# Late expert rows: adds cut into column quarters, four dots moved ahead, the final norm row in another room

**Trace summary.** How to read it: one execution, slowest core, us unless ns; L and a number is a source line. 1 busy time by engine, 2 the same in 40 slices (tenths; PEclk the granted TensorE clock), 3 DMA queues, 4 the chain that set the end, 5 groups by cost and what they waited for, 6 DMA issues and landing times.

```text
span 2199.3 us, 24157 instructions
## 1 busy us (share of the span) xinstructions
PE 1657.9 (75%) x9551; PEld 1444.3 (66%) x9551; DVE 1593.4 (72%) x1830; ACT 817.4 (37%) x1131; POOL 766.4 (35%) x490
## 2 busy tenths in 40 slices
PE   8979999999999997001000134389999999999997
PEld 7859977999998797001000033378887888888885
DVE  5424435433465577999999999866788888888887
ACT  4323335343333432000000397964434333444443
POOL 0301200000000003666666667402455455554552
PEclk9989987999999999555555555589999999999999
DMA  7475540455566555989989889707999999999995
GB/s 251 158 260 176 172 134 1 136 190 174 189 216 226 171 172 194 416 347 353 364 350 356 347 354 389 310 22 288 365 380 428 406 394 393 388 388 400 396 395 224
DMA packets 142649, 619.83 MB, mean 282 GB/s; under 512 B 9680, under 2 KB 20192, under 8 KB 84464
## 3 DMA queue, kind: packets, MB, share of 16 engines
q0 software_dynamic: 46352, 336.11, 38.7%
q1 hardware_dynamic: 93712, 280.05, 35.0%
q10 hardware_dynamic: 2512, 2.75, 0.4%
HBM read 616.77 MB, written 2.10 MB: 281 GB/s over the span
## 4 chain that ended last, share of the span: by engine, by line
PE 65%; DVE 26%; ACT 5%; DMA 2%; issue 1%; POOL 0%; SPq 0%; DVEq 0%; ACTq 0%
PE psum L572 63%; DVE down_rows L1895 16%; DVE u_lo L1987 1%; ACT oh L1424 1%; DVE xres L1999 1%; ACT u_hi L1462 1%; DMA raw<-in_w_in_dram 1%; DVE late_rows L1895 1%; ACT oh L1432 1%; ACT W L1437 1%; DVE w_lo L1557 1%; PE psum L789 0%; DMA down_rows<-in_peer_expert_down_dram,eidx 0%; DVE onehot L1852 0%; DVE onehot L1849 0%
## 5 line engine op out<-in xcount | busy, mean ns | idle before, releaser
L1058 POOL DMA_INDIRECT down_rows<-in_peer_expert_down_dram,eidx x192 | 365.0, 1901 | 788.3 <-DVE w_lo L1557 597.6
L1557 DVE TENSOR_TENSOR w_lo<-raw,w_hi 128x2048 fp32r<-128x2048 f32 x124 | 285.5, 2303 | 365.2 <-ACT w_hi L1141 365.0
L1895 DVE CUSTOM_DVE_ANT_0 down_rows<-down_rows,xn 128x2048 f32<-128x2048 f32 x192 | 429.2, 2287 | 10.3 <-DMA down_rows<-in_peer_expert_down_dram,eidx 8.9
L572 PE MATMUL psum<-u_hi,c_hi 128*128 128x512 f32 x1024 | 400.8, 391 | 12.4 <-DVE u_lo L1987 9.1
L572 PE MATMUL psum<-u_lo,c_hi 128*128 128x512 f32 x1024 | 399.6, 390 | 0.0
L572 PE MATMUL psum<-u_hi,c_lo 128*128 128x512 f32 x1024 | 399.4, 390 | 0.0
L1141 ACT CAST w_hi<-raw 128x2048 fp32r<-128x2048 f32 x124 | 236.1, 1904 | 435.2 <-PE psum L572 406.7
L1987 DVE TENSOR_TENSOR u_lo<-u_raw,u_hi 128x2048 fp32r<-128x2048 f32 x128 | 298.1, 2329 | 125.7 <-ACT u_hi L1462 125.5
L572 PE MATMUL psum<-act_hi,w_hi 128*128 128x256 f32 x1088 | 310.7, 286 | 8.5 <-DVE w_lo L1557 8.5
L572 PE MATMUL psum<-act_lo,w_hi 128*128 128x256 f32 x1088 | 309.2, 284 | 0.0
L572 PE MATMUL psum<-act_hi,w_lo 128*128 128x256 f32 x1088 | 309.2, 284 | 0.0
(11 more groups left out here) (287 smaller groups left out, 2432.1 us busy)
## 6 DMA issues: line engine op xcount, KB each, us to landing
u_raw<-in_peer_expert_up_dram SPq DMA_DIRECT2D x128, 1024.0 KB
raw<-in_w_in_dram SPq DMA_DIRECT2D x76, 1024.0 KB, 5.0
raw<-in_w_out_dram SPq DMA_DIRECT2D x16, 1024.0 KB, 5.1
raw<-in_peer_w_query_dram SPq DMA_DIRECT2D x16, 1024.0 KB, 5.0
raw<-in_w_up_nsa_dram SPq DMA_DIRECT2D x8, 1024.0 KB, 5.0
raw<-in_w_up_fox_dram SPq DMA_DIRECT2D x8, 1024.0 KB, 5.0
raw<-in_k_cmp_w_dram SPq DMA_DIRECT2D x4, 1024.0 KB, 5.2
raw<-in_v_cmp_w_dram SPq DMA_DIRECT2D x4, 1024.0 KB, 8.2
```

The costliest lines, as they stand in the source:

```text
L572: return nc.tensor.matmul(*a, skip_group_check=True, **k)
L1058: nc.gpsimd.indirect_dma_start(rows[:], None, table, bass.IndirectOffsetOnAxis(ap=eidx[:, half, slot:slot + 1], axis=0)).then_inc(landed, 16)
L1557: tt(w_lo[:, p % 2], raw[:, p], f32(w_hi[:, p % 2]), ALU.subtract).then_inc(lo_done, 1)
L1895: return V.tensor_tensor_reduce(out=rows[:], in0=rows[:], in1=xn[:, half, :], scale=1.0, scalar=0.0, op0=ALU.mult, op1=ALU.add, accum_out=out)
```

**Timings so far.**

| what | value |
|---|---|
| median of 3 runs | 2196.9 us (2195.3 to 2197.76) |
| profiled execution | 2201.09 us, span 2199.3 us |
| PE / DVE / ACT / POOL busy | 1657.9 / 1593.4 / 817.4 / 766.4 us |
| u_lo, 128 of 128x2048 (DVE) | 298.1 us busy, mean 2329 ns |
| u_hi, 128 (ACT) | 244.1 us busy, mean 1907 ns |
| c_lo, 128 (POOL) | 184.1 us busy, mean 1438 ns |
| row dots of the dense rows, 192 (DVE) | 429.2 us busy, mean 2287 ns |
| PE waiting for u_lo, from 1590 us on | 9.1 us |
| DMA from 1650 to 2150 us | 399 GB/s, busy share 0.99 |

**Task.**

```python
def chunk(args):                      # C = 128 tokens, HK = 128 experts each
    xi, ei, gi = args
    u = expert_down[ei]
    a = jax.nn.gelu(jnp.einsum('cd,ced->ce', xi, u)).astype(jnp.float32)
    w = (a * gi).astype(xi.dtype)
    return jnp.einsum('ce,ced->cd', w, expert_up[ei])
...
x = x + peer(rms_norm(x, norm_ffn_gain[l]), ...)
return rms_norm(x, norm_final_gain)
```

**Change tried.** The late dots are one per chunk, in chunks 1, 3, ... 15 and 17 to 68; there are 60 of them now, and the other four (`pre_dot`) are done within `weights(1)`, ahead of the pair spreading, from the ring of dense rows. The 64 adds are cut into 256 column quarters, spread evenly over the chunks 69 to 127, four or five in a chunk; a run of quarters of one row is one instruction. The idle products ahead of each batch of pairs are three instead of four. `final_row` is at 26 KB instead of 10 KB and is loaded beside the fourth last chunk. `residual()` stands before `final(0)`.

```diff
--- before.py
+++ after.py
@@ -136,9 +136,11 @@
 LATE_FREE = (16, 16, 32, 32, 0)
 LATE_EARLY = (1, 3, 5, 7, 9, 11, 13, 15)
 LATE_C0 = 17
-LATE_TWICE = 12
 LATE_A = 32
-IDLE = 4
+IDLE = 3
+PRE = 4
+LATE_ADD = 69
+QUARTER = D // 4
 BT = 4
 NB = P // BT
 PAIRS = P // 2
@@ -200,7 +202,7 @@
         keysT = at("keysT", [P, 2 * PEER_H, NKEYS], 106)
         keys = at("keys", [P, 2, PEER_H, HD], 114)
         ffn_row = at("ffn_row", [P, D], 122)
-        final_row = at("final_row", [P, D], 10)
+        final_row = at("final_row", [P, D], 26)
 
         qn = at("qn", [P, HALVES, NSA_H, HD], 138)
         qnT = at("qnT", [P, NSA_H, SEQ], 146)
@@ -471,14 +473,24 @@
         def last_unit(hs):
             return hs if hs < FOX_H else FOX_H + 2 * (hs - FOX_H) + 1
 
-        late_step = list(LATE_EARLY)
-        for i in range(LATE_C0, NKEYS):
-            late_step += [i, i] if (i - LATE_C0) % LATE_TWICE == LATE_TWICE - 1 else [i]
-        late_step = late_step[:2 * LATE]
-        assert len(late_step) == 2 * LATE
+        late_pieces = {i: [] for i in range(NKEYS)}
+        dot_steps = list(LATE_EARLY) + list(range(LATE_C0, LATE_ADD))
+        assert len(dot_steps) == LATE - PRE
+        for j, i in enumerate(dot_steps):
+            late_pieces[i].append((j, 0, 4))
+        adds = NKEYS - LATE_ADD
+        for i in range(LATE_ADD, NKEYS):
+            q, end = 4 * LATE * (i - LATE_ADD) // adds, 4 * LATE * (i - LATE_ADD + 1) // adds
+            while q < end:
+                stop = min(end, q // 4 * 4 + 4)
+                late_pieces[i].append((LATE - PRE + q // 4, q % 4, (stop - 1) % 4 + 1))
+                q = stop
+        LATE_OPS = 2 * LATE - PRE
+        late_first = [min(i for i in late_pieces for piece in late_pieces[i] if piece[0] == j) for j in range(LATE_OPS)]
+        late_step = [max(i for i in late_pieces for piece in late_pieces[i] if piece[0] == j) for j in range(LATE_OPS)]
         late_slot, late_turn, late_before = [], [], []
         last_op = {}
-        for j, i in enumerate(late_step):
+        for j, i in enumerate(late_first):
             free = [r for r in range(len(LATE_AT)) if LATE_FREE[r] < i or LATE_FREE[r] == 0]
             r = min(free, key=lambda r: last_op.get(r, -1))
             late_slot.append(r)
@@ -556,9 +568,9 @@
                 if i >= 4:
                     sp.wait_ge(chunk_used, i - 3)
                 sp.dma_start(u_raw[i % 4][:], up_v[:, i, :]).then_inc(u_loaded[i % 4], 16)
-
-            sp.wait_ge(late_used, 2 * LATE)
-            sp.dma_start(final_row[:], norm_final_gain.unsqueeze(0).partition_broadcast(P)).then_inc(row_loaded, 16)
+                if i == NKEYS - 4:
+                    sp.dma_start(final_row[:], norm_final_gain.unsqueeze(0).partition_broadcast(P)).then_inc(row_loaded, 16)
+
             for half in range(HALVES):
                 for q, cs in enumerate(OUT_COLS):
                     sp.wait_ge(y_done, 2 * half + q + 1)
@@ -1058,7 +1070,7 @@
                 nc.gpsimd.indirect_dma_start(rows[:], None, table, bass.IndirectOffsetOnAxis(
                     ap=eidx[:, half, slot:slot + 1], axis=0)).then_inc(landed, 16)
 
-            for t in range(NG * GS):
+            for t in range(NG * GS + PRE):
                 half, slot = t // SLOTS, t % SLOTS
                 if slot % (2 * TOPK) == 0:
                     pool.wait_ge(eidx_done, t // (2 * TOPK) + 1)
@@ -1086,18 +1098,19 @@
                     pool.wait_ge(W_ps, NB + NB1)
                 else:
                     pool.wait_ge(c_lo_done, LATE_FREE[r])
-                gather(late_rows[r], (peer_expert_down if j < LATE else peer_expert_up)[0], 1, DENSE[1] + j % LATE,
-                       late_in[r])
+                dots_ = j < LATE - PRE
+                gather(late_rows[r], (peer_expert_down if dots_ else peer_expert_up)[0], 1,
+                       DENSE[1] + (j + PRE if dots_ else j - (LATE - PRE)), late_in[r])
 
             pool.wait_ge(eidx_done, HALVES * PEER_H // 2)
             late_gather(0)
             issued = 1
             for i in range(NKEYS):
                 c_low(i)
-                while issued < 2 * LATE and i >= late_after(issued) + (late_before[issued] is not None):
+                while issued < LATE_OPS and i >= late_after(issued) + (late_before[issued] is not None):
                     late_gather(issued)
                     issued += 1
-            for j in range(issued, 2 * LATE):
+            for j in range(issued, LATE_OPS):
                 late_gather(j)
 
 
@@ -1485,6 +1498,7 @@
 
             gelu_tanh_of(1)
             weights_out_pairs()
+            act.wait_ge(down_used, NG * GS + PRE)
             for b in range(NB1):
                 spread_pairs_out(b)
             act.wait_ge(W_out, NB + NB1)
@@ -1494,9 +1508,9 @@
             for i in range(2, NKEYS):
                 c_high(i)
                 u_high(i)
-                if i == late_step[LATE_A] + 1:
+                if i == late_step[LATE_A - PRE] + 1:
                     late_tanh(1)
-                if i == late_step[LATE] + 1:
+                if i == late_step[LATE - PRE] + 1:
                     late_tanh(2)
             sqrt_table()
             for half in range(HALVES):
@@ -1959,6 +1973,8 @@
                 g1, g2 = (pabf[:, l].rearrange("p h s -> p (h s)")[:, 0:DENSE[half]] for l in range(2))
                 a = dots[:, half, 0:DENSE[half]]
                 gelu_inner(a, g1, g2)
+                for j in range(PRE if half else 0):
+                    pre_dot(j)
                 gelu_outer(half + 1, a, gw[half].rearrange("p h s -> p (h s)")[:, 0:DENSE[half]], g1, g2, w_done)
 
             def one_hots_0(b):
@@ -1989,17 +2005,26 @@
             def late_dot(j):
                 r = late_slot[j]
                 dve.wait_ge(late_in[r], 16 * late_turn[j])
-                row_dot(late_rows[r], 1, late_dots[:, j:j + 1]).then_inc(late_used, 1)
-
-            def late_add(j):
-                r, slot = late_slot[j], DENSE[1] + j - LATE
+                row_dot(late_rows[r], 1, late_dots[:, j + PRE:j + PRE + 1]).then_inc(late_used, 1)
+
+            def late_add(j, q0, q1):
+                r, slot = late_slot[j], DENSE[1] + j - (LATE - PRE)
                 w = gw[1].rearrange("p h s -> p (h s)")[:, slot:slot + 1]
+                cs = slice(QUARTER * q0, QUARTER * q1)
                 dve.wait_ge(late_in[r], 16 * late_turn[j])
                 dve.wait_ge(late_used, j)
-                stt(xres[:, 1, :], late_rows[r][:], w, xres[:, 1, :], ALU.mult, ALU.add).then_inc(late_used, 1)
+                ins = stt(xres[:, 1, cs], late_rows[r][:, cs], w, xres[:, 1, cs], ALU.mult, ALU.add)
+                if q1 == 4:
+                    ins.then_inc(late_used, 1)
+
+            def pre_dot(j):
+                t = NG * GS + j
+                dve.wait_ge(down_in[t % RING], t // RING * 16 + 16)
+                row_dot(down_rows[t % RING], 1, late_dots[:, j:j + 1]).then_inc(down_used, 1)
 
             def late_inner(lo, hi):
-                dve.wait_ge(late_used, hi)
+                dve.wait_ge(late_used, hi - PRE)
+                dve.wait_ge(down_used, NG * GS + PRE)
                 gelu_inner(late_dots[:, lo:hi], late_g[:, 0], late_g[:, 1])
 
             def late_weights(turn, lo, hi):
@@ -2007,18 +2032,18 @@
                 gelu_outer(HALVES + turn, late_dots[:, lo:hi], g, late_g[:, 0], late_g[:, 1], w_done)
                 dve.wait_ge(w_done, HALVES + turn)
 
-            def late_op(j):
-                if j < LATE:
+            def late_op(j, q0, q1):
+                if j < LATE - PRE:
                     late_dot(j)
                 else:
-                    late_add(j)
-                if j == LATE_A:
+                    late_add(j, q0, q1)
+                if j == LATE_A - PRE:
                     late_inner(0, LATE_A)
-                if j == LATE_A + 3:
+                if j == LATE_A - PRE + 3:
                     late_weights(1, 0, LATE_A)
-                if j == LATE:
+                if j == LATE - PRE and q0 == 0:
                     late_inner(LATE_A, LATE)
-                if j == LATE + 3:
+                if j == LATE - PRE + 3 and q0 == 0:
                     late_weights(2, LATE_A, LATE)
 
             def residual():
@@ -2084,12 +2109,11 @@
             dve.wait_ge(W_ps, NB + NB1)
             for i in range(1, NKEYS):
                 u_low(i)
-                for j in range(2 * LATE):
-                    if late_step[j] == i:
-                        late_op(j)
-            dve.wait_ge(late_used, 2 * LATE)
+                for j, q0, q1 in late_pieces[i]:
+                    late_op(j, q0, q1)
+            dve.wait_ge(late_used, LATE_OPS)
+            residual()
             final(0)
-            residual()
             final(1)
 
 

```

**Forecast.** TensorE was taken to set the pace of the chunk stage, 5.45 us a chunk. From 2196.9 us, -11.3 (doubles), +8.5 (dots), -2.3 (idle products) and -2.9 (end) gave 2188.9 us; predicted 2189, range 2185 to 2194.

**Outcome.** The kernel needs nearly the same time, 0.17% less.

Twenty runs of each kernel gave 2194.4 us after (2191.93 to 2197.09) and 2198.22 us before (2195.3 to 2201.51). The ratio is 0.9983, 95% interval 0.9976 to 0.999: the change is worth 3.8 us (2.2 to 5.3), 0.17%.

The account below looks back on a forecast made before the run.

Parts of the forecast that it names:

- The failed step: Chunk stage: VectorE's work averages 5.0 us a chunk, at most 5.6; u_lo's 0.89 us slack takes peaks; no new stall.
- The doubles: Chunk stage: nine chunks with two whole late operations cost TensorE some 1.25 us each; removing them saves 11.3 us.
- The four dots: Ahead of the pair spreading: four dots of 2.2 us with nothing hiding them, less 0.3 us, add 8.5 us.
- The end: After the last matmul: the residual no longer queues behind the final row's load and half 0's 2.48 us, saving 2.9 us.
- The idle products: Pair spreading: one product fewer saves 0.29 us in each of 16 batches; ScalarE's copies leave about 2.3 us of it.
- VectorE's pieces: Add chunks: a column quarter takes VectorE 0.53 us, and each piece has 0.15 to 0.3 us fixed.
- The sum: Whole kernel: 2196.9 us less 11.3, plus 8.5, less 2.3, less 2.9 gives 2188.9 us.

**Why the prediction was wrong.**

The direction was right, and four terms came out near their sizes, but the change gave 3.8 us where 7.9 us were forecast, and 2194.4 us lies above the range of 2185 to 2194. "Late starts" below is what the chunks from the third to the last take above 5.44 us each, the time of an undisturbed one.

**Main cause of the small gain.** The change pays for its largest saving twice. In the kernel before, late starts cost 11.9 us, nearly all at nine chunks with two whole operations on VectorE (doubles). Two parts of the change remove doubles. Cutting the adds into quarters does it for nothing outside the chunks. Moving four dots ahead of the pair spreading does it too, and costs 8.4 us of bare path (from the 57th dense dot to the weights' transposes: 401.8 us before, 410.2 us after). With the adds whole again and the dots left ahead, late starts were 5.4 us: so the dots, with the last double moved to the last chunk, take away 6.4 us for their 8.4. With the dots put back behind the chunks and the quarters kept, late starts were 6.7 us; with both parts they are 3.5 us. So beside the quarters the dots buy only 3.2 us, and the kernel without them took 2188.5 us, 5.9 us less than the changed one. What gain there is can be had from the end of the change alone (the final norm's row loaded early, the residual first): added to the kernel before, it took 2195.6 us, a ratio of 0.9982 against 0.9983 for the whole change. The forecast had the cost of the dots as a term, 8.5 us, so it is the cause of the small gain, not of the miss.

**The failed step: that VectorE's average load is under 5.45 us a chunk, that the 0.89 us of slack of u_lo takes the peaks, and that therefore no new stall comes.** It counted VectorE's time in an add chunk and left out GpSimd, which in the same 5.44 us must make c_lo and issue the gathers. 3.5 us of late starts remained, where none were forecast. They lie mainly at the four chunks with two gathers, at 0.7 us each: most of that is one late start of 0.53 to 0.61 us, at which c_lo is the last to end, 0.59 us after u_lo in the first of the four. The rest, 0.09 to 0.17 us each, is a wait for u_lo one chunk earlier. With the second gather left out of these chunks, late starts fell from 3.50 to 0.72 us. The deeper cause is that VectorE's steady work makes GpSimd slow: with the adds at a quarter of their width and all gathers kept, a gather took 1.11 us instead of 2.31 on average, a c_lo 0.74 us instead of 1.72, and late starts were 0.02 us. The trace of before already had the sign. The first gather below starts 0.15 us ahead of a u_lo and takes 0.96 us; the second starts within the second add of a double (2031.28 to 2033.92 us), the third within the next u_lo, and they take 2.84 and 1.88 us:

```profile
2026.47 0.96 POOL L1058 DMA_INDIRECT late_rows<-in_peer_expert_up_dram,eidx  x1
...
2031.91 2.84 POOL L1058 DMA_INDIRECT late_rows<-in_peer_expert_up_dram,eidx  x1
2035.06 1.88 POOL L1058 DMA_INDIRECT late_rows<-in_peer_expert_up_dram,eidx  x1 [0.30 <-issue]
```

VectorE over the same time:

```profile
2026.62 2.29 DVE L1987 TENSOR_TENSOR u_lo<-u_raw,u_hi 128x2048 fp32r<-128x2048 f32 x1 [0.89 <-ACT u_hi L1462]
2028.83 5.10 DVE L1999 SCALAR_TENSOR_TENSOR xres<-late_rows,gw,xres 128x2048 f32<-128x2048 f32 x2
2033.85 2.28 DVE L1987 TENSOR_TENSOR u_lo<-u_raw,u_hi 128x2048 fp32r<-128x2048 f32 x1
```

This holds without exception in the eight traces of this study. The 642 late gathers that start while VectorE is idle take 0.93 to 0.98 us, whatever starts beside them. The 358 that start within a VectorE operation end 0.81 to 0.85 us after that operation's end. In the kernel before these are 33 of 128 gathers, in the changed one 66 of 124. So a gather waits for the VectorE operation under way, and it is the gaps of VectorE that make it short.

The Trainium skill, page "SBUF — State Buffer", section "SBUF: two separate sides", says that VectorE and GpSimd share one pair of ports as an exclusive lock for a whole instruction, and that a VectorE operation with two SBUF inputs takes part in it against a GpSimd operation that reads SBUF. This case's traces agree: u_lo and the adds have two SBUF inputs, and c_lo goes from 0.74 us undisturbed to 2.87 us beside them, longer by 2.1 us, about one u_lo of 2.29 us; a c_lo that starts within a VectorE operation ends some 0.6 us after it in 837 of 850 cases. By that rule work that fills VectorE's gaps lengthens GpSimd's instructions, as the quarters did.

**The doubles**, forecast at 11.3 us for nine: 11.9 us in the trace. Right. **The four dots**, forecast at +8.5 us: +8.4 us. Right. **The end**, forecast at -2.9 us: -2.5 us between the two traces and -2.7 us with the end changed alone. Right in kind, 0.2 to 0.4 us smaller.

**The idle products**, forecast at -2.3 us. Once the granted clock is at 1.00 a batch takes 2.04 us on average instead of 2.18 us, and 16 times 0.14 us is 2.2 us, as forecast. The whole pair spreading is 2.9 us shorter between the two traces, since its second batch, during which the clock rose from 0.50, took 2.52 us instead of 3.17. Over the eight traces it took 37.7 to 38.5 us with three products (five traces) and 40.1 to 41.0 us with four (three traces). With the fourth product put back in the changed kernel it was 2.0 us longer, and the kernel took 2196.5 us (ratio to before 0.9993 instead of 0.9983). But the two chunks behind the spreading take 7.1 to 10.0 us as the granted clock falls or not, and this varies between executions of like kernels, so the size in timed runs is known only to a microsecond or two.

**VectorE's pieces.** The forecast had 0.53 us for each quarter and 0.15 to 0.3 us for each piece, so 0.68 to 0.83 us for a piece of one quarter. Measured between 1470 and 2193 us: 0.86 us for one quarter, 1.40, 1.86 and 2.54 us for two, three and four. Undisturbed, with the adds at a quarter of their width, 128, 256, 384 and 512 columns took 0.35, 0.48, 0.62 and 0.75 us, which is 0.53 us for 512 columns and 0.22 us for a piece. So the forecast had the pieces right for themselves. What is above it goes with GpSimd: a whole row took 2.35 us where it started with GpSimd idle (four times) and 2.82 us where it started within a c_lo (eight times). VectorE was busy for 63.4 of 66 us in the add chunks, and yet u_lo cost TensorE little there.

**The sum.** The three stages that agree between traces give +8.43 - 8.36 - 2.54 = -2.5 us. The measured -3.8 us leaves -1.3 us for the pair spreading, the clock behind it and the start, where the two traces have -4.2 us. Those places scatter by 3 us from one execution to the next, so the 6.7 us between the two profiled executions overstate the gain; which of them gave less in the timed runs stays open. The reference point moved as well: three runs had given 2196.9 us for before, twenty gave 2198.2, and 1.3 us of the 5.4 us between forecast and result are this. Of the other 4.1 us, 3.5 us are the late starts that were not forecast, 0.4 us the end and some 1 us the spreading with the clock behind it; the doubles, 0.6 us dearer than forecast, take that much off.

**What to carry to other kernels.**

Before filling the last gaps of an engine, list every engine that must finish in the same period, with its worst case and not its average. Here VectorE fitted and GpSimd, which needs VectorE's gaps, did not. When two parts of a change serve the same end, price each beside the other: once the quarters had spread the work, moving four operations of 2.2 us to the bare path bought 3.2 us for 8.4. And time each part by itself: here the smallest part alone gave as much as the whole.

**What the runs showed of the hardware.**

- An indirect gather's issue on GpSimd took 0.93 to 0.98 us when it started with VectorE idle (642 cases), even where a u_lo started 0.15 us later. When it started within one of VectorE's operations of this stage, it ended 0.81 to 0.85 us after that operation (358 cases) and took up to 2.98 us.
- A c_lo of 128x256 took 0.74 us alone and up to 2.87 us. It goes both ways: in the changed kernel the 24 u_lo that started within a c_lo took 2.63 us on average, and those that started with GpSimd idle 2.29 us. The 89 that started within a gather took 2.32 us on average, the longest 2.89 us; so a gather under way as a rule costs VectorE nothing.
- The load of the final norm's row, 1 MB beside the last chunks, made the load of expert rows issued behind it take 9.7 to 13.1 us, where the one ahead of it took 7.1 to 8.8 us. In four of the seven traces with it no chunk waited for its rows; the others had one start late by 0.30, 0.31 and 1.49 us.
- The granted clock fell to 0.50 for some microseconds behind the pair spreading in most traces and stayed at 1.00 in two of them; the same two chunks took 8.7 to 10.0 us or 7.1 us. What decides it was not found.
